# State-space tables built ahead of the fifth frame tile, nine load slots in place of five, and a layer norm set between frame tiles, in a two-layer streaming encoder on eight cores

## The chip, the cores and the metric

The kernel runs as one program on all eight NeuronCores of one Trainium2 chip. Each core computes 256 of 2048 prompt frames and, redundantly, the 32 sample frames. The metric is the device time in microseconds of the slowest core. Engines are named TensorE (PE), VectorE (DVE), ScalarE (ACT), GpSimd (POOL) and SyncE (SP); SP only issues DMAs here, and ScalarE's queue issues some too.

## The reference, cut to what matters

```python
# D_MODEL 1024, SEQ 2048, DEC_SEQ 32, 32 SSM groups of 16 channels and 64 states, CHUNK 64, WINDOW 128
for layer in range(2):
    shift, scale, gate = split(c @ w_ada[layer] + b_ada[layer], 3)
    h = rms_norm(x, norm_g[layer]) * (1.0 + scale) + shift
    if layer == 0:
        q, k, v, g_a, u, g_s = split(h @ w_in_even)
        o_a = sliding_window_attention(rope(q), rope(k), v, sinks)      # own chunk and the two before
        o_s = ssm_branch(u, h0, ...)                                     # below
        out = concat([o_a * silu(g_a), o_s * silu(g_s)]) @ w_out_even
    else:
        b, c_g, hv, g_c = split(h @ w_in_odd)
        out = (silu(g_c) * b * short_conv(c_g * hv)) @ w_out_odd
    x = x + gate * out
y = rms_norm(x, final_g)

def ssm_branch(u, h0, ...):              # per group and state, complex
    abar = exp(dt * a);  bb = (abar - 1) / a * b
    h[t] = abar * h[t-1] + bb @ u[t]     # over all frames of the sequence
    y[t] = real(c @ h[t]) + d * u[t]
    a, gl = split(gelu(y) @ w_glu + b_glu);  return a * sigmoid(gl)
```

## The kernel before

The state of the state-space layer (SSM) at a core's first own frame depends on all frames ahead of it. Instead of exchanging states, each core takes 2048 frames that end with its own (zeros where the sequence has not begun), in 16 **frame tiles** of 128, and computes only the SSM input u for them: the norm's scale and the modulation are folded into the weights (`fold_w`, 4 x 512 KB, lying in `late`), so a frame tile needs only a product with the folded weights, a factor per frame from the mean square, and a bias row. Everything else (q, k, v, gates, attention, layer 1) is computed for the 296 own frames and 480 key frames alone.

All matrix products of weights are done in three passes (`three`: high x high, high x low, low x high). So each tile of frames or weights is loaded to a `raw` slot, rounded by ScalarE (high part), and the rest is made by a GpSimd subtraction of 1024 columns (low part). Work of a frame tile t, by engine: SP loads ("cols", t); ScalarE `round_frames(t)` (which waits for the tile five earlier to be through TensorE) and `square_frames(t)`; GpSimd the split; VectorE `sum_squares(t)` (three adds; its last one frees the raw slot) and `frames_out(t)` (scale and bias from PSUM to `ut`); TensorE `frames_tile(t)`, 24 matmuls of 512 columns, and for every four tiles `mean_squares(g)`, after which VectorE and GpSimd (`inverse_roots(g)`) make the factors; ScalarE's queue `move_frames(t)`, a DMA that lays the rows as chunk rows in `u_rows`. Four moved tiles make a block b: `turn_inputs(b)` transposes it, `turned_inputs(b)` copies it out of PSUM, `chunk_states(b)` multiplies it with the B-power tables, VectorE's `turn_states(b)`, GpSimd's `add_turned(b)` and VectorE's `recurrence(b)` carry the state through it.

Tables: VectorE builds cos/sin tables (`tables`), the powers of a times b (`b_powers(0)`, `(1)`), and half of the powers of a times c (`c_powers`); GpSimd `a_powers`, `c_first` and the other half of `c_powers` (three operations for each half). TensorE turns them (`b_powers(n)`, eight banks) and forms the Toeplitz rows (`toeplitz_rows(m)`); ScalarE copies them (`set_inputs`, `set_toeplitz`), and stores them to a DRAM scratch (`store_outputs`, four DMAs; `store_toeplitz`, eight DMAs of 512 packets each), from where they are loaded later ("intra", "cout"). The upper triangle of the scratch is cleared by SP with two writes of 1 MB.

The modulation vectors come from 48 loads ("ada", i), used by TensorE in pairs (`ada_pair(n)`), eight loads to a part; after each part VectorE and ScalarE copy rows out (`gather`), TensorE turns them (`ada_turn`, "the turn"), and VectorE adds the bias (`set_mod`). Part 1 (the second turn) gives the shift that `bias_row` multiplies with `fold_w`.

Every engine's order is written out by hand, and each runs its list in order. Loads come in the one order `LOADS` through a ring of `NRAW` = 5 slots: load n waits until load n - 5 has been used. PSUM banks 0 to 6 go round over the uses listed in `order()`, each waiting for what frees the one before in its bank. Weight tiles (`DENSE`) go through six split buffers (`NPAIR`); a frame tile's split parts lie in two of these and in `hh`/`hl`, the place of the layer's normed input. The norm of layer 0 (`square(0, k)`, `add_squares(0, k)`, `norm_sums(0)`, `mean(0)`, `inverse_root(0)`, `diagonal(0)`, `norm_rows(0)`, then `scale(0, k)` and `shift(0, k)` for eight column blocks k) runs after all frame tiles. Its input xw lies in `late`, over the Toeplitz rows `kt_rows` and the folded weights.

## Time and profile before

| | us |
|---|---|
| median of 3 runs | 663.89 |
| lowest, highest | 663.51, 681.17 |
| the profiled execution | 667.95 |
| its span on the slowest core (core 2) | 666.1 |
| spans of the eight cores | 651.9 to 666.1 |
| busy in that span: TensorE, VectorE, GpSimd, ScalarE | 515.1, 333.5, 291.3, 203.0 |

Terms are read against the profiled execution and its span; the median of the runs is the time that a change is measured by.

### The profile page before, as it was taken

The numbers are of one execution on the slowest core, as the hardware profiler recorded it, in microseconds if no ns is written. First come the engines' busy times: TensorE is split into PE (matmuls) and PEld (weight loads), VectorE is DVE, ScalarE is ACT, GpSimd is POOL, SyncE is SP. The second block draws the span as 40 slices with busy tenths as digits, with TensorE's granted clock in tenths as the row PEclk, the third lists the DMA queues.
The fourth block names the chain that finished last, engine by engine and source line by source line (L and its number), as shares of the span: only waits on it lengthen the run. The fifth ranks groups of instructions, "written<-read, shape, count | busy, mean of one in ns | idle before, by whom it ended". The sixth has DMA issues, their size and how long they took to land.

```text
span 666.1 us, 9138 instructions; the slowest of 8 cores (651.9 to 666.1 us)
## 1 busy us (share of the span) xinstructions
PE 515.1 (77%) x3574; PEld 430.3 (65%) x3574; DVE 333.5 (50%) x665; ACT 203.0 (30%) x381; POOL 291.3 (44%) x200
## 2 busy tenths in 40 slices
PE   2486537978396977193994989999696999999992
PEld 0164323867286856093794786777594889999891
DVE  6797508991257639910286307735226214332512
ACT  2421240243111144122131345614333434334420
POOL 1082554340140572543248102104373677878760
PEclk9998778978677978697787999869797899999996
DMA  8942470757708163502520874313573556543302
GB/s 230 295 149 94 129 217 12 148 159 183 117 27 234 19 126 95 176 31 69 159 91 6 279 223 144 109 64 137 211 243 136 190 190 226 158 182 137 122 1 84
DMA packets 35614, 93.26 MB, mean 140 GB/s; under 512 B 7076, under 2 KB 14020, under 8 KB 35172
## 3 DMA queue, kind: packets, MB, share of 16 engines
q1 hardware_dynamic: 23584, 80.76, 37.0%
q10 hardware_dynamic: 11988, 11.93, 8.7%
q8 instruction: 28, 0.46, 0.3%
q14 instruction: 14, 0.11, 0.1%
HBM read 81.65 MB, written 6.77 MB: 133 GB/s over the span
## 4 chain that ended last, share of the span: by engine, by line
PE 48%; DVE 11%; POOL 4%; DMA 3%; issue 3%; ACT 1%; POOLq 0%; DVEq 0%; SPq 0%; ACTq 0%
PE banks L455 12%; PE banks L456 11%; PE banks L457 11%; PE banks L779 3%; PE banks L439 3%; PE banks L641 2%; DVE ts L1578 2%; DVE ssm L1528 2%; DVE hl L1585 2%; POOL pair L1214 1%; DMA raw<-in_ada 1%; DMA raw<-ssm_scratch 1%; PE banks L525 1%; PE banks L553 1%; PE banks L669 1%
## 5 line engine op out<-in xcount | busy, mean ns | idle before, releaser
L1214 POOL TENSOR_TENSOR pair<-raw,pair 128x1024 fp32r<-128x1024 f32 x66 | 157.5, 2407 | 112.8 <-ACT pair L823 112.6
L455 PE MATMUL banks<-hh,pair 128*128 128x288 f32 (+3 forms) x488 | 154.2, 316 | 13.9 <-DVE hl L1592 7.0
L456 PE MATMUL banks<-hl,pair 128*128 128x288 f32 (+3 forms) x488 | 150.4, 308 | 0.0
L457 PE MATMUL banks<-hh,pair 128*128 128x288 f32 (+3 forms) x488 | 149.6, 307 | 0.0
L455 PEld LDWEIGHTS banks<-hh,pair 128*128 128x128 f32 x488 | 96.0, 197 | 31.5 <-issue 12.7
L456 PEld LDWEIGHTS banks<-hl,pair 128*128 128x128 f32 x488 | 96.6, 198 | 0.4
L457 PEld LDWEIGHTS banks<-hh,pair 128*128 128x128 f32 x488 | 96.3, 197 | 0.3
L823 ACT ACTIVATE pair<-raw 128x1024 fp32r<-128x1024 f32 x66 | 67.5, 1052 | 39.0 <-DMA raw<-in_dense 32.0
L439 PE MATMUL banks<-raw,vecs 128*2 128x512 f32 x192 | 33.4, 776 | 46.7 <-DMA raw<-in_ada 46.7
L455 PE MATMUL banks<-pair,hh 128*128 128x512 f32 (+1 forms) x120 | 44.9, 374 | 6.9 <-POOL hl L1265 4.0
L1265 POOL TENSOR_TENSOR hl<-raw,hh 128x1024 fp32r<-128x1024 f32 x9 | 21.3, 2363 | 52.9 <-ACT hh L996 52.8
L456 PE MATMUL banks<-pair,hh 128*128 128x512 f32 (+1 forms) x120 | 43.7, 364 | 0.0
L457 PE MATMUL banks<-pair,hl 128*128 128x512 f32 (+1 forms) x120 | 43.5, 362 | 0.0
L1265 POOL TENSOR_TENSOR pair<-raw,pair 128x1024 fp32r<-128x1024 f32 x7 | 18.4, 2630 | 51.1 <-ACT pair L996 51.1
L439 PEld LDWEIGHTS banks<-raw,vecs 128*2 128x2 f32 x192 | 2.8, 82 | 57.5 <-issue 57.5
L553 PE MATMUL banks<-ssm,xin_g 128*64 128x64 f32 (+1 forms) x512 | 23.2, 276 | 18.5 <-DVE ssm L1490 18.1
L553 PEld LDWEIGHTS banks<-ssm,xin_g 128*64 128x64 f32 x512 | 22.7, 190 | 19.1 <-DVE ssm L1490 18.6
L455 PEld LDWEIGHTS banks<-pair,hh 128*128 128x128 f32 x120 | 23.7, 198 | 14.2 <-POOL hl L1265 4.9
L1666 DVE SCALAR_TENSOR_TENSOR late<-banks,mod,late 128x32 f32<-128x32 f32 (+2 forms) x32 | 10.4, 365 | 42.6 <-PE banks L457 42.6
L1247 POOL TENSOR_TENSOR ssm<-ssm 128x512 f32<-128x512 f32 (+1 forms) x10 | 10.8, 1080 | 47.6 <-DVE ssm L1507 47.6
L455 PE MATMUL banks<-pair 128*128 128x512 f32 x56 | 23.7, 423 | 7.9 <-DVE frames_mem L1464 4.3
L834 ACT ACTIVATE ts<-late 128x480 f32<-128x480 f32 (+2 forms) x24 | 11.7, 497 | 57.0 <-DVE late L1666 24.3
(237 smaller groups left out, 937.6 us busy)
## 6 DMA issues: line engine op xcount, KB each, us to landing
raw<-in_dense SPq DMA_DIRECT2D x66, 512.0 KB, 4.3
raw<-in_ada SPq DMA_DIRECT2D x48, 512.0 KB, 5.4
raw<-in_cols SPq DMA_DIRECT2D x16, 512.0 KB, 6.1
u_rows<-frames_mem ACTq DMA_DIRECT2D x16, 256.0 KB, 5.5
raw<-ssm_scratch SPq DMA_DIRECT2D x8, 512.0 KB, 5.7
late<-in_fold SPq DMA_DIRECT2D x4, 512.0 KB, 8.9
ssm_scratch<-xin_g SPq DMA_DIRECT2D x2, 1024.0 KB, 10.4
raw<-in_glu SPq DMA_DIRECT2D x4, 512.0 KB, 4.2
```

The lines of the kernel that those rows point to most:

```text
L439: mm = pe.matmul(group(ada_bank, 2 * odd + h), c_in[:, 2 * m + odd, :], w[:, 512 * h:512 * h + 512], start=(m == 0), stop=(m == 3))
L455: pe.matmul(o, ah, bh, start=first_, stop=False)
L456: pe.matmul(o, ah, bl, start=False, stop=False)
L457: return pe.matmul(o, al, bh, start=False, stop=last_)
L553: mm = pe.matmul(o[HD * gg:HD * gg + HD, i * n:(i + 1) * n], xin[:, r, at, HD * gg:HD * gg + HD], uT[:, 2 * at + gg, 0:n], start=True, sto ...
L641: mm = pe.matmul(o[0:nq, 256 * a + at:256 * a + at + n], q[rows, h % HPK, c0:c0 + nq], keys, start=t >= 2, stop=True, skip_group_check=True)
L779: mm = pe.matmul(o[:, 0:N], w[:, k, part * P:(part + 1) * P], yT[:, k, :], start=(k == 0), stop=(k == 3))
L823: act.activation(parts(n % NPAIR)[0], slot(("dense", n)), ACT.Copy).then_inc(E["rounded"], 1)
L1214: pool.tensor_tensor(lo, slot(("dense", n)), hi.bitcast(F32), ALU.subtract)\
L1265: pool.tensor_tensor(lo, slot(("cols", t)), hi.bitcast(F32), ALU.subtract).then_inc(E["x_split"], 1)
L1528: dve.tensor_tensor_scan(wk[2 * r + 1][:, 0:NQ * n], coef[:, 0:NQ * n], wk[2 * r][:, 0:NQ * n], 0.0, ALU.mult, ALU.add).then_inc(E["scanne ...
L1578: dve.scalar_tensor_tensor(out=sq[:, k % 2, cols], in0=source(l)[:, k, cols], scalar=gscale[:, l, k, s:s + 1], in1=o[:, cols], op0=ALU.mul ...
```

## The change

It touches the order of the lists, the slots and a few places in memory; the arithmetic is the same.

- Loads: eight ada loads, then frame 0, and the next ada loads in between (8, 9 behind frame 0; 10 to 13 behind frame 1; 14, 15 behind frame 2). Frames 7 to 10 (`WIDE`) get four slots of their own in the place of `fold_w`, open once the bias row is done; all other loads go through the ring of five.
- VectorE makes two products ahead of `tables()`, so that GpSimd's `a_powers` can start there. `b_powers(0)` comes ahead of `sum_squares(1)`, `b_powers(1)` behind it, then `c_powers` ahead of the sum of frame 3. GpSimd does `c_first` and all `c_powers` behind the splits of frames 0 to 2.
- TensorE: bias row, B powers and Toeplitz rows directly behind frame tile 3; then tiles 4 to 15 with the turned inputs and states in between, the norm of layer 0 between tiles 12 and 14, `values()` ahead of the chunk states 2, ada pairs 8 to 10 each one place or two later.
- `kt_rows` moves from `late` to partitions 96 to 111 of `u_rows`. The clearing writes only the upper triangle, from a small `zeros` tile (64 rows x 32 groups x 48 or 112 columns, that is, two DMAs of 2048 packets of 192 and 448 B). `store_toeplitz` moves from ScalarE's to SP's queue, behind frame 12.
- `turned_inputs(0)`, `(1)`, `(2)` go from VectorE to ScalarE. "v" becomes the first dense load.

```diff
-DENSE = ([f"u{i}" for i in range(4)] + ["k", "v"] + ...
+DENSE = (["v"] + [f"u{i}" for i in range(4)] + ["k"] + ...
...
-    seq = [("ada", i) for i in range(10)] + [("cols", 0), ("cols", 1)]
...
+    seq = [("ada", i) for i in range(8)]
+    for t in range(NTILE):
         seq.append(("cols", t))
+        seq += [("ada", i) for i in ((8, 9), (10, 11, 12, 13), (14, 15), ())[min(t, 3)]]
...
+            def clear_upper():
+                sp.wait_ge(E["filled"], 5)
+                for half, m in enumerate((48, 112)):
+                    rows = slice(HD * half, HD * half + HD)
+                    sp.dma_start(scratch[0].rearrange("p (g m) -> p g m", g=GROUPS)[rows, :, 0:m],
+                                 zeros[rows, 0:m].unsqueeze(1).to_broadcast([HD, GROUPS, m])).then_inc(E["zeroed"], 16)
...
+                elif kind == "cols":
+                    sp.wait_ge(*filled("brow"))
...
             mean_squares(0)                 # TensorE
-            frames_tile(4)
             ada_turn(1)
             bias_row()
-            frames_tile(5)
-            mean_squares(1)
-            for t in (6, 7, 8):
-                frames_tile(t)
-            mean_squares(2)
             for n in range(8):
                 b_powers(n)
             for m in range(4):
                 toeplitz_rows(m)
+            frames_tile(4)
+            frames_tile(5)
+            mean_squares(1)
+            frames_tile(6)
+            frames_tile(7)
+            turn_inputs(0)
+            frames_tile(8)
+            mean_squares(2)
+            chunk_states(0)
             frames_tile(9)
...
+            mean_squares(3)
+            frames_tile(12)
             chunk_states(1)
...
             norm_sums(0)
+            frames_tile(13)
             norm_rows(0)
+            frames_tile(14)
+            frames_tile(15)
             turn_inputs(2)
+            values()
             chunk_states(2)
...
+            project("k", 0, W)
+            project("q0")
             ada_pair(8)
...
+            project("q1")
             ada_pair(9)
...
+                elif t == 8:                # ScalarE
+                    set_inputs()
+                    set_toeplitz()
                 elif t == 9:
+                    store_outputs()
+                    for n in range(4):
+                        move_frames(n)
...
+                elif t == 13:
+                    for k in range(4):
+                        square(0, k)
+                    move_frames(10)
+                    move_frames(11)
...
+            a_powers()                      # GpSimd
...
+                if t == 0:
                     c_first()
+                elif t in (1, 2):
+                    for part in range(3):
+                        c_powers(t - 1, part)
+                if t in (4, 7, 11):
+                    inverse_roots((4, 7, 11).index(t))
...
+            b_powers(0)                     # VectorE
             sum_squares(1)
-            b_powers(0)
+            b_powers(1)
...
+            diagonal(0)
+            frames_out(13)
+            scale(0, 0)
+            scale(0, 1)
+            frames_out(14)
+            for k in (2, 3, 4):
+                scale(0, k)
+            frames_out(15)
```

## Rows read from the trace of the kernel before

**Rows 1.** Table by windows: window, length, busy us (instructions) by engine, clock, DMA

```profile
217.20:239.10 21.90, 21.90 (x100) 18.12 (x99) 11.20 (x22) 3.53 (x6) 13.40 (x11) 1.00 0.17 32
266.70:306.40 39.70, 25.18 (x176) 22.29 (x176) 18.16 (x29) 6.71 (x10) 16.62 (x10) 0.83 0.32 101
306.40:338.90 32.50, 21.46 (x236) 18.52 (x240) 7.93 (x19) 6.31 (x11) 12.41 (x10) 0.68 0.45 147
358.60:666.10 307.50, 274.56 (x1868) 239.55 (x1868) 117.97 (x262) 116.00 (x254) 150.40 (x87) 0.91 0.45 154
```

**Rows 2.** Timeline of TensorE: start, us, line, operation, count [idle before, releaser]

```profile
99.28 1.87 PE L448 MATMUL banks<-vecs,late 128*128 128x4 f32 x8 [11.33 <-ACT late L864]
101.42 8.76 PE L485 MATMUL banks<-late,mod 128*128 128x512 f32 x16 [0.27 <-DVE mod L1424]
...
184.21 6.59 PE L553 MATMUL banks<-ssm,xin_g 128*64 128x64 f32 x128 [12.03 <-DVE ssm L1490]
...
210.90 5.32 PE L553 MATMUL banks<-ssm,xin_g 128*64 128x64 f32 x128 [5.30 <-DVE ssm L1490]
...
281.16 1.89 PE L439 MATMUL banks<-raw,vecs 128*2 128x512 f32 x8 [14.47 <-DMA raw<-in_ada]
...
317.01 1.88 PE L439 MATMUL banks<-raw,vecs 128*2 128x512 f32 x8 [10.67 <-DMA raw<-in_ada]
...
333.02 5.81 PE L553 MATMUL banks<-ssm,xin_g 128*64 128x68 f32 x128 [0.43 <-issue]
...
358.58 1.84 PE L448 MATMUL banks<-vecs,frames_mem 128*128 128x4 f32 x8 [5.40 <-DVE frames_mem L1416]
```

**Rows 3.** Timeline of ScalarE and its queue, 150 to 180 us

```profile
151.86 0.56 ACTq L953 DMA_DIRECT2D ssm_scratch<-ssm  x1
...
153.18 5.30 ACTq L953 DMA_DIRECT2D ssm_scratch<-kvr  x2
...
164.63 12.22 ACTq L972 DMA_DIRECT2D ssm_scratch<-late  x8
176.95 1.06 ACT L996 ACTIVATE hh<-raw 128x1024 fp32r<-128x1024 f32 x1 [13.07 <-issue]
```

**Rows 4.** Timeline of VectorE, up to 84 us

```profile
21.68 0.17 DVE L1439 COPY small<-small 128x16 f32<-128x16 f32 x1
...
33.80 2.21 DVE L1691 TENSOR_SCALAR small<-small 128x16 f32<-128x16 f32 x1
...
51.02 0.69 DVE L1673 TENSOR_TENSOR raw<-raw 128x512 f32<-128x512 f32 x1
...
52.42 1.08 DVE L1727 TENSOR_TENSOR ssm<-ts,ssm 128x896 f32<-128x896 f32 x1
...
75.63 2.03 DVE L1674 TENSOR_TENSOR raw<-raw 128x256 f32<-128x256 f32 x1
```

**Rows 5.** Timeline of GpSimd, 30 to 90 us

```profile
33.60 4.71 POOL L1265 TENSOR_TENSOR pair<-raw,pair 128x1024 fp32r<-128x1024 f32 x2 [30.37 <-ACT pair L996]
...
72.70 2.35 POOL L1265 TENSOR_TENSOR hl<-raw,hh 128x1024 fp32r<-128x1024 f32 x1 [7.72 <-ACT hh L996]
```

**Rows 6.** DMA issues: name, count, KB each, median us from issue to landing

```profile
raw<-in_dense SPq DMA_DIRECT2D x66, 512.0 KB, 4.3
...
u_rows<-frames_mem ACTq DMA_DIRECT2D x16, 256.0 KB, 5.5
```

**Rows 7.** Timelines of VectorE (scans) and GpSimd (adds) at two recurrences

```profile
196.11 6.63 DVE L1528 TENSOR_TENSOR_SCAN ssm<-coef,ssm 128x1024 f32<-128x1024 f32 x2 [2.70 <-issue]
...
217.04 1.29 POOL L1247 TENSOR_TENSOR ssm<-ssm 128x512 f32<-128x512 f32 x1 [16.45 <-DVE ssm L1507]
```

**Rows 8.** Table by windows: the scaling, and k, v and q0

```profile
251.20:265.70 14.50, 11.33 (x149) 8.90 (x149) 13.88 (x34) 6.94 (x16) 2.85 (x2) 0.87 0.30 96
282.90:306.40 23.50, 23.44 (x172) 22.15 (x168) 3.35 (x12) 4.28 (x7) 7.08 (x4) 0.94 0.13 45
```

**Rows 9.** Timelines of ScalarE and GpSimd behind q0

```profile
306.38 1.67 ACT L876 ACTIVATE ts<-banks 32x296 f32<-32x296 f32 x4 [12.35 <-PE banks L457]
308.12 0.81 POOL L1256 TENSOR_TENSOR ts<-ts,kvr 128x296 f32<-128x296 f32 x1 [8.89 <-ACT ts L876]
```

More of the change, by code:

```diff
@@ L90, in loads, with slots @@
     return seq
+def slots():
+    at, held, count, ring = {}, {}, {}, 0
+    for what in LOADS:
+        if what[0] == "cols" and what[1] in WIDE:
+            s = NRAW + WIDE.index(what[1])
+        else:
+            s, ring = ring % NRAW, ring + 1
+        count[s] = count.get(s, 0) + 1
+        at[what] = (s, count[s], held.get(s))
+        held[s] = what
+    return at
 LOADS = loads()
-AT = {what: n for n, what in enumerate(LOADS)}
+AT = slots()
 VEC = {}
@@ L114, in order, with inputs, states @@
     uses = []
-    state = {"u": 0, "x": 0}
-    def turns(b):
+    state = {"x": 0}
+    def inputs(b):
         out = [(f"ut{b}_{a}", ("u_turned", 4 * b + a + 1)) for a in range(4)]
-        if b == NB - 1:
-            out.append(("uts", ("us_turned", 1)))
+        return out + ([("uts", ("us_turned", 1))] if b == NB - 1 else [])
+    def states(b):
+        out = []
         for h in range(4 if b == NB - 1 else 2):
@@ L1746, in _ @@
             dve.wait_ge(E["brow_set"], 1)
[L1747 to L1748 removed]
+            for t in range(4):
+                frames_out(t)
             for t in (5, 6, 7):
                 sum_squares(t)
[L1751 to L1760 removed]
```

276 lines of the change are left out of this document (137 added, 139 removed).

## The prediction, made before the changed kernel was run

> **What bounds the kernel now.** I read the table by windows first, because the share of busy time differs from stage to stage. From 358.6 us on TensorE is busy 274.6 of 307.5 us, and the change touches nothing there; before that it is busy 25.2 of 39.7 and 21.5 of 32.5 us [rows 1]. So the question is how early the unchanged tail can start. TensorE's timeline then names its waits: 11.3 us ahead of the second turn of the modulation rows, 12.0 us ahead of the first chunk states, 5.3 us ahead of the second, 14.5 and 10.7 us ahead of the ada pairs 8 and 9, 5.4 us ahead of the third turn [rows 2]. The waits for VectorE are really waits for ScalarE's queue: before the 12.0 us wait, ScalarE had spent 12.2 us issuing eight stores of the Toeplitz rows, with the next frame tile queued behind [rows 3]. A wait also slows what follows: the 128 chunk-state matmuls take 6.59 us after the long wait and 5.32 after the shorter one [rows 2], and the granted clock is 0.83 and 0.68 in the two stretches with the waits at the pairs, that is, in part its 1.2 GHz level, against 1.00 in the unbroken tiles 12 to 15 [rows 1].
>
> **Part 1: frames 0 to 3 and the tables.** VectorE and GpSimd exclude each other on two-input SBUF work: a 16-column VectorE operation, 0.17 us alone, takes 2.21 us while GpSimd subtracts for 4.71 us, and in the square sums of frame 3 one VectorE operation gets through per GpSimd operation of 2.35 us [rows 4, 5]. The change puts the GpSimd tables (c_first, and two c_powers of three 1024-column operations each) straight behind frames 0, 1 and 2, against VectorE's own tables. The Trainium skill says the same of both directions ("SBUF — State Buffer", section "Who interferes with whom"): a pair of ports is locked for a whole instruction, so work moved next to VectorE's doesn't overlap. The row agrees; it speaks against this edit.
> The rest of this part, step by step. a_powers now collides with the cos/sin tables, which end at 21.9 us [rows 4]; the same small operations stretched by 1.0 us when both ran, for the whole I take 1.5, less the slack of 0.8 to the ada pair that the gather waits for, plus 0.5 for the two products moved ahead: with it the fold ends at some 34.0 instead of 32.8. Setup, the sum of frame 0, and the powers cost VectorE 2.7 + 1.5 + 0.9 + 2.7 + 2.5 us; one block of b_powers is 6 x 1.08 [rows 4] = 6.5; a square sum is 0.69+0.43+0.29 = 1.4 [rows 4]. GpSimd holds two subtractions and the first c_powers, five 1024-column operations of 2.35 [rows 5], and c_first with 512 columns, some 13 us, until 48. 34.0 + 13 + VectorE's own 18.2 is 65.2; about 1 us overlaps. So: square sum 0 at 50, powers done at 56, b_powers(0) 62.7, square sum 1 at **64**. (Without exclusion it would end at 53.) Here is the new wait: ada 11 waits for the slot of frame 0 (50) and frame 2 for the slot of frame 1 (64), because b_powers(0) now stands ahead of that sum. A load lands 4.3 us after its issue [rows 6], rounding is 1.1 [rows 3], splitting 2.4: frame tile 2 runs from 72.4 to 80, where it ran at 49.9. Frame 3 follows at 82.8 to 88.5. VectorE still has the square sum 2, c_powers(0) and (1) of three 1024-column operations each (1.2 apiece, by the 896-column 1.08), the gather of 1.4 and square sum 3, in turns with five GpSimd operations: 95.6. Mean squares, turn and bias row (0.9 + 1.9 + 8.8 [rows 2]) end at **107.3**, now 110.2. So the late slots and the exclusion eat nearly all that leaving frame 4 and the 11.3 us wait out of this part gives.
>
> **Part 2: B powers and Toeplitz.** frames_out 0 to 3 free the banks (to 112). The four late slots open with the bias row, so frames 7 and 8 land at 111.8 and 113.6; ScalarE reaches set_inputs after rounding 8 and squaring 7, at 116.3. Eight copies of 512 columns at 0.6 (half the rounding's 1024) and the Toeplitz matmuls behind them: frame tile 4 starts at **125.5**. At 162.7 the old kernel had the same tables and tiles 0 to 8 done; five tiles at 22.0/4 = 5.5 us [rows 1] put the old one at an equivalent 135.2, so the change is 9.7 us ahead here. The clearing of the scratch is now 4096 packets under 512 B on SP instead of two plain 1 MB writes. The trace shows no such transfer; nearest are the eight stores of 512 packets each, also 4096, at 12.2 us [rows 3], and the two of 2048 in all at 5.3, that is, 10.6 for 4096. It starts behind frame 6 at 83.5 and SP must be free at 107.3, so 12 us are hidden by a cover of 24; at nothing for the old form's 0.9 us, the same. The Toeplitz stores move from ScalarE's to SP's queue: there they hold frames 13 to 15 from 127.4 to 139.6, which are wanted after 188: nothing, and ScalarE is rid of 12.2 us.
>
> **Part 3: frames 4 to 11.** GpSimd's inverse_roots(1) stands behind the split of frame 7 and waits for the mean squares after tile 5 (137.7), so split 8 ends at 141.6. On ScalarE the square of frame 8 is followed by store_outputs (four stores, from 151.9 to 158.5 now, 6.6 us [rows 3]) and only then by the moves of frames 0 to 3. Those land 5.5 us after issue [rows 6]: 157.5. Tiles 6 and 7 are over at 148.8, so TensorE waits 8.7 us. Behind it: turn_inputs(0) to 161.3, tile 8, mean squares at 168.5 (waiting for the sum of frame 11, whose square is queued behind the turned copies, now ScalarE's), chunk states 0 to 175, tiles 9 to 11 to 191.7, turn_inputs(1) to **195.5**.
>
> **Part 4: frames 12 to 15 with the norm.** The third mean squares need frame 15's sum. The chain: recurrence(0) (two scans of 6.6 us together beside a GpSimd subtraction, behind four adds of 1.3 [rows 7]) ends at 187.5, frames_out(9), move 9, rounding 13, squares and adds of the layer 0 norm in turns with splits 13 to 15, and square 15 at 206.8. TensorE idles 13 us, to 209. Then tile 12, chunk states 1 (222), norm sums, tile 13 (229.3), a wait for diagonal to 235.1, norm rows, tiles 14 and 15 (249.1). The scaling of eight column blocks, 1.7 us each (14.5 us together, with TensorE busy 11.3 of it [rows 8]), runs between the tiles instead of behind them and ends at **257**, where it ended at 265.7. TensorE has by then not done the chunk states 2 and sample inputs, 11 us, which used that time before.
>
> **Part 5: up to the third turn.** values (13.3 of the 23.4 us that k, v and q0 took [rows 8]) fills 257 to 270.5, chunk states 2 and sample inputs 11.2, k 5.5, q0 3.6: q0 is full at 291. Pair 8 moves behind q0 and its load lands at 287.7: the 14.5 us wait is gone, with the low clock after it. Pair 9 hangs on the same chain as now: q0 full, swap 1.7, rotation 1.7, split of q3 2.3, load 4.9, together the 10.7 us of the wait [rows 2, 9]. With k only 3.6 us ahead of q0, GpSimd is 1.6 late: 303.3. q1 now runs under it, so TensorE waits 7.7 instead of 10.7. From the start of pair 9 to the end of chunk states 3 it is now 338.8 - 317.0 = 21.8 us [rows 2]; q1 and pair 10, some 6.2, no longer stand in between: it ends at **319**, against 338.8. From there VectorE's chain to the third turn is 358.6 - 338.8 = 19.8 us as now; TensorE has 15.5 us of work in it, so that the pair 10 that moved behind is covered.
>
> **Sum.** 338.8 - 319.0 = 19.8 us. The profiled execution took 667.95 us (span 666.1), 4.1 over the median of 663.9: 648.1 less 4.1 is **644 us**. The bounds: part 1 runs with no exclusion (x_summed of frame 1 at 53 and 3 us less after) gives 14 us more; 15 us less if every VectorE operation there waits a full GpSimd one, or if the loops of parts 3 and 4 close later. 628 to 662.
>
> **Rivals.**
> (a) VectorE and GpSimd run mostly side by side in part 1: **630 us**. For it: copies and PSUM reads pass unhindered. Against it: what VectorE did beside GpSimd [rows 4, 5]. Chance 0.17.
> (b) The work comes early but the in-order queues of frames 8 to 15 give it back: the 13 us wait ahead of the third mean squares becomes 26, since squares, moves, splits and adds now stand in one queue each on ScalarE and GpSimd: **657 us**. For it: two of the present waits (12.0, 5.3) are of that kind. Against it: the moved Toeplitz stores. Chance 0.24.
> (c) Slower: the 4096 small packets of the clearing hold SP, with frames 7 and 8 behind them, and every tile behind those. It decides from 24 us on. At four times the row price, 49 us, tile 4 is 25 us late: **669 us**. Against it: TensorE needs nothing from that queue before 107. The Trainium skill ("DMA: Bandwidth & Descriptors", section "Specifications") has transfers under 512 B fall below line rate through a read-modify-write; at an estimated double of the row's price the cover is over by 0.6 us. Chance 0.07.
> (d) The low clock stays on through single tiles between waits (tiles at 10.2 us for 5.5: five of them cost the gain): 668 us. Against it: 5.3 us for the second chunk states right behind a 5.3 us wait [rows 2]. Chance 0.03.
> The forecast has 0.49. About 2% is what a measurement of this kernel can tell from no change: 650.6 and 677.2 are the bounds. Faster by over 2%: (a), and most of the forecast, 0.64; within: (b) and the rest, 0.31; slower by over 2%: 0.05. The range, 628 to 662, leaves out (c), (d) and the ends.
>
> **What would show it.** Right: frame tile 2 not before 70 us; bias row ending near 107; tile 4 near 125; a wait of 8 to 10 us ahead of the first turned inputs, and one of over 10 ahead of the third mean squares; no wait at pair 8 and 6 to 9 us at pair 9; chunk states 3 ending 15 to 25 us earlier; the same 307 us behind the third turn. Wrong: any of these off by over 5 us, above all GpSimd operations that don't stretch VectorE's, or a tail that slows as it starts earlier.

## The result, and the profile of the changed kernel

The kernel after takes 672.97 us (median of 4 runs, 669.07 to 682.29) against 663.7 us; the ratio is 1.0111, interval 1.0064 to 1.0157. It is 1.1% slower, by the interval not by chance but by less than the 2% from which a change is called slower here; 644 us was forecast. The profiled execution took 669.07 us, with a span of 667.3 us on core 6. (Comparisons here leave out executions in which one die ran disturbed; cores 6 and 7 had a somewhat lower clock in the profile after, so the main times below are also given as medians over the eight cores of a profiled execution.)

TensorE's timeline after, the rows that answer to [rows 2]; idle time before a row stands in brackets:

```profile
92.97 1.85 PE L488 MATMUL banks<-vecs,late 128*128 128x4 f32 x8
95.09 8.82 PE L525 MATMUL banks<-late,mod 128*128 128x512 f32 x16 [0.27 <-DVE mod L1487]
...
163.28 3.79 PE L565 MATMUL banks<-ident,u_rows 64*128 64x64 f32 x32 [12.33 <-DMA u_rows<-frames_mem]
...
203.45 0.40 PE L516 MATMUL banks<-ones,sums_masks 128*128 128x1 f32 x2 [0.52 <-DVE sums_masks L1744]
208.65 0.58 PE L516 MATMUL banks<-ones,sums_masks 128*128 128x1 f32 x2 [4.80 <-DVE sums_masks L1744]
213.84 0.59 PE L516 MATMUL banks<-ones,sums_masks 128*128 128x1 f32 x2 [4.61 <-DVE sums_masks L1744]
215.23 0.59 PE L516 MATMUL banks<-ones,sums_masks 128*128 128x1 f32 x2 [0.80 <-DVE sums_masks L1744]
...
266.36 0.45 PE L495 MATMUL banks<-pair,hh 128*128 128x128 f32 x1 [3.50 <-DVE hl L1652]
...
292.12 5.84 PE L593 MATMUL banks<-ssm,xin_g 128*64 128x64 f32 x128
...
312.67 1.04 PE L479 MATMUL banks<-raw,vecs 128*2 128x512 f32 x8 [0.40 <-DMA raw<-in_ada]
...
329.80 1.88 PE L479 MATMUL banks<-raw,vecs 128*2 128x512 f32 x8 [12.63 <-DMA raw<-in_ada]
...
365.03 1.84 PE L488 MATMUL banks<-vecs,frames_mem 128*128 128x4 f32 x8 [4.11 <-DVE frames_mem L1479]
```

The reader sees what the change was meant to do: the 11.3 us wait ahead of the bias row is gone, so is the 14.5 us wait at pair 8 (0.4 now). New ones stand in other places: 12.3 us ahead of the first turned inputs, 10.7 us in four pieces at mean squares 3, and pair 9's wait has grown from 10.7 to 12.6 us. The third turn of the modulation, from which the rest is unchanged, begins at 365.0 instead of 358.6 us.

The table by windows after (window, length, busy us and instructions by engine, granted clock, DMA): the scaling, values(), up to q0, up to the fourth turned inputs, and the tail, to be laid beside [rows 1, 8]:

```profile
245.20:266.30 21.10, 17.66 (x80) 14.61 (x79) 14.78 (x36) 7.74 (x17) 0.00 (x0) 0.70 0.12 25
266.36:292.19 25.83, 25.83 (x122) 25.71 (x124) 0.69 (x1) 5.87 (x9) 11.62 (x5) 0.50 0.53 156
292.19:312.30 20.11, 20.09 (x201) 17.98 (x200) 15.31 (x15) 5.94 (x8) 11.54 (x7) 0.90 0.22 72
312.30:339.50 27.20, 13.77 (x106) 10.84 (x106) 9.48 (x24) 6.41 (x12) 15.49 (x10) 0.65 0.47 165
365.00:667.30 302.30, 267.91 (x1868) 234.65 (x1868) 117.47 (x262) 116.33 (x254) 150.57 (x87) 0.92 0.47 156
```

The second row is the one to stop at. values(), 120 matmuls of 128 columns, keeps TensorE busy without a gap for 25.83 us, at a granted clock of 0.50: its 1.2 GHz level, from first to last. In the kernel before the same 120 matmuls took 13.51 us at 1.00, on every one of the eight cores; after, 25.83 us on every one. A busy engine is here an engine at half speed, which the share of busy time doesn't show. The scaling, 14.5 us before [rows 8], takes 21.1 us, now that it stands between frames 14 and 15.

Where the lead goes, as medians over the eight cores (before / after): TensorE ends mean squares 3 at 215.7 / 214.2, the norm rows at 245.5 / 242.6; VectorE ends the scaling at 264.2 / 262.8; VectorE's rotation product of q1 is out at 323.8 / 317.2; the last scan ends at 345.7 / 351.0; the third turn's matmuls begin at 355.9 / 361.3, and VectorE's addition that sets the result ends at 362.6 / 367.9; last instruction 656.4 / 663.8. So the change is 1.5 to 3 us ahead up to the norm, and 6.6 ahead at q1, since pair 8's wait is gone; between q1 and the last scan 12 us are lost.

### The profile page after: what moved, and what is told of

Same layout as the page of the kernel before. It is cut to its first block, busy times and chain, and to the rows that moved or that the text cites. A ratio compares the mean times of both kernels' runs of the same rounds, so it can differ in the third digit from the quotient of the medians.

```text
span 667.3 us, 9150 instructions; the slowest of 8 cores (656.3 to 667.3 us)
## 1 busy us (share of the span) xinstructions
PE 528.5 (79%) x3574; PEld 445.0 (67%) x3574; DVE 329.7 (49%) x653; ACT 208.2 (31%) x393; POOL 291.2 (44%) x200
## 4 chain that ended last, share of the span: by engine, by line
PE 54%; DVE 24%; DMA 7%; POOL 5%; issue 4%; ACT 2%; ACTq 1%; SPq 0%; DVEq 0%; POOLq 0%
PE banks L495 12%; PE banks L496 12%; PE banks L497 12%; DVE ssm L1595 4%; PE banks L823 2%; PE banks L479 2%; DVE ssm L1574 2%; DMA u_rows<-frames_mem 2%; PE banks L682 2%; PE banks L593 2%; DVE ts L1418 2%; PE banks L551 1%; DMA raw<-in_cols 1%; PE banks L525 1%; DVE raw L1740 1%
## 5 line engine op out<-in xcount | busy, mean ns | idle before, releaser
L1275 POOL TENSOR_TENSOR pair<-raw,pair 128x1024 fp32r<-128x1024 f32 x66 | 159.7, 2439 | 140.6 <-ACT pair L867 140.6
L495 PE MATMUL banks<-hh,pair 128*128 128x288 f32 (+3 forms) x488 | 151.7, 311 | 15.9 <-DVE hl L1659 9.1
L497 PE MATMUL banks<-hh,pair 128*128 128x288 f32 (+3 forms) x488 | 147.9, 303 | 0.0
L495 PEld LDWEIGHTS banks<-hh,pair 128*128 128x128 f32 x488 | 94.1, 193 | 31.0 <-issue 10.4
L497 PEld LDWEIGHTS banks<-hh,pair 128*128 128x128 f32 x488 | 94.6, 194 | 0.2
L495 PE MATMUL banks<-pair,hh 128*128 128x512 f32 (+1 forms) x120 | 55.3, 461 | 17.6 <-POOL hl L1327 14.1
L496 PE MATMUL banks<-pair,hh 128*128 128x512 f32 (+1 forms) x120 | 53.0, 441 | 0.0
L497 PE MATMUL banks<-pair,hl 128*128 128x512 f32 (+1 forms) x120 | 52.9, 441 | 0.0
L495 PEld LDWEIGHTS banks<-pair,hh 128*128 128x128 f32 x120 | 31.9, 266 | 24.9 <-POOL hl L1327 16.4
L496 PEld LDWEIGHTS banks<-pair,hh 128*128 128x128 f32 x120 | 32.1, 267 | 4.3 <-issue 0.5
L497 PEld LDWEIGHTS banks<-pair,hl 128*128 128x128 f32 x120 | 31.6, 264 | 4.3
L495 PE MATMUL banks<-pair 128*128 128x512 f32 x56 | 24.7, 441 | 9.0 <-POOL pair L1327 9.0
L1327 POOL TENSOR_TENSOR hl<-raw,hh 128x1024 fp32r<-128x1024 f32 x6 | 15.0, 2501 | 31.2 <-ACT hh L1036 31.1
L890 ACT ACTIVATE hh<-ts,mod 128x32 fp32r<-128x32 f32 (+2 forms) x32 | 12.7, 449 | 50.1 <-DVE ts L1645 50.1
L1299 POOL TENSOR_TENSOR mean_sq<-mean_sq,half_exp 128x4 f32<-128x4 f32 x4 | 4.6, 1144 | 51.7 <-DVE mean_sq L1750 51.7
```

Of the source, the lines that this page charges most:

```text
L495: pe.matmul(o, ah, bh, start=first_, stop=False)
L496: pe.matmul(o, ah, bl, start=False, stop=False)
L497: return pe.matmul(o, al, bh, start=False, stop=last_)
L1275: pool.tensor_tensor(lo, slot(("dense", n)), hi.bitcast(F32), ALU.subtract)\
L1327: pool.tensor_tensor(lo, slot(("cols", t)), hi.bitcast(F32), ALU.subtract).then_inc(E["x_split"], 1)
```

## The experiments

Fifteen kernels in all. "Values" is the time from the first to the last of the 120 matmuls. "Third turn" is, from here on, the end of VectorE's addition that sets the result of the third turn (6.7 us behind the start of the turn's matmuls in the kernels before and after, down to 1.3 in e11, so the two are not interchangeable). These and "end" are medians over the cores of the profiled execution; the ratio is to the kernel before, run beside it on the same chip (where no interval could be given, single times stand instead; before had a median of 666.5 to 667.4 beside them).

| kernel | values us | third turn | end | ratio, or times |
|---|---|---|---|---|
| before | 13.5 | 362.6 | 656.4 | 1 |
| after | 25.8 | 367.9 | 663.8 | 1.0111 (1.0064 to 1.0157) |
| e1 after, matmuls ahead of values | 13.5 | 353.7 | 650.5 | 0.9889 (0.9838 to 0.9939) |
| e2 after, v back behind k | 13.5 | 349.2 | 647.6 | 0.9820 (0.9781 to 0.9859) |
| e3 after, pair 9 later | 25.8 | 357.3 | 655.1 | 0.9927 (0.9898 to 0.9957) |
| e4 after, moves first | 25.8 | 367.5 | 663.6 | 1.0107 (1.0063 to 1.0151) |
| e5 e2 with e3 | 13.5 | 344.0 | 642.2 | 0.9741 (0.9699 to 0.9784) |
| e6 e5, matmuls in three waits | 13.5 | 342.9 | 641.4 | 0.9731 (0.9662 to 0.9800) |
| e7 e5, norm behind the tiles | 25.8 | 350.5 | 647.9 | 656.0 |
| e8 before, pairs 8 to 10 later | 25.2 | 347.1 | 644.1 | 653.6, 654.0 |
| e9 after, e1 with e3 | 13.5 | 346.9 | 641.0 | 0.9760 (0.9649 to 0.9872) |
| e10 e8, matmuls ahead of values | 13.6 | 336.3 | 632.6 | 0.9711 (0.9628 to 0.9793) |
| e11 e7, matmuls ahead of values | 13.6 | 335.5 | 632.0 | 0.9751 (0.9686 to 0.9816) |
| e12 e5, turned inputs 2 first | 24.7 | 356.0 | 656.4 | 0.9973 (0.9917 to 1.0029) |
| e13 e11, turned inputs 2 interleaved | 13.5 | 339.2 | 631.5 | 646.1 |
| e14 e13, pair 11 later | 13.5 | 339.8 | 635.0 | 0.9779 (0.9709 to 0.9849) |
| e15 e10, pair 11 later | 13.6 | 335.0 | 631.4 | 0.9581 (0.9542 to 0.9621) |

### e1: 512-column matmuls in the wait ahead of values()

```
 o = take(pe, "v")
+for n in (8, 10, 12, 14):
+    pe.wait_ge(E["h_lo"], n)
+    for _ in range(4):
+        pe.matmul(o[:, :], w[0][:, 0, :], parts(pair_of(INDEX["v"]))[0][:, 512:1024], start=True, stop=True)
 pe.wait_ge(E["h_lo"], 16)
```

> Kernel after plus sixteen matmuls of 512 columns in the wait ahead of values(), four behind each of the marks h_lo 8, 10, 12, 14; their result is overwritten. Theory A (short matmuls keep the granted clock at 1.2 GHz): after's TensorE is at 1.2 GHz from 262 us on and stays there through all of values() (120 matmuls of 128 columns, 25.8 us, always busy) and chunk_states(2), until 296 us, although it is never idle; 512-column matmuls ahead of it bring the clock up first, values() falls to 13 to 15 us, starts up to 3 us later, and the third turn and the end come 7 to 10 us earlier: 663 to 666. Rival B (the clock follows something that the fillers don't change, such as time since the waits): values() stays at 25 us and the time is 672 to 676. Rival C (values() is not on the path, the load of modulation pair 9 is): values() shrinks, the wait ahead of pair 9 grows from 12.6 to over 20 us, time 672.

TensorE of this kernel (core 3), the same places, first by windows, then the added matmuls and pair 9:

```profile
246.00:265.40 19.40, 19.40 (x94) 16.09 (x93) 12.69 (x32) 8.38 (x17) 1.55 (x1) 0.89 0.14 27
265.25:278.76 13.51, 13.51 (x123) 13.43 (x123) 0.69 (x1) 4.26 (x7) 10.32 (x5) 1.00 0.89 279
278.76:296.90 18.14, 18.14 (x205) 16.13 (x208) 13.74 (x15) 5.89 (x8) 11.99 (x7) 1.00 0.25 75
```

```profile
259.88 5.53 PE L656 MATMUL banks<-pair 128*128 128x512 f32 x16
...
314.74 1.89 PE L479 MATMUL banks<-raw,vecs 128*2 128x512 f32 x8 [13.39 <-DMA raw<-in_ada]
```

The same 120 matmuls take 13.51 us at 1.00, 12.3 us less. The added ones, 5.5 us, cost little: values() starts 1.8 us behind the end of the scaling instead of 0.1 (medians), and since the scaling ended 1.7 us earlier in this run, at 262.9 us in both kernels. The third turn comes 14.2 us earlier, the ratio falls by 0.022, some 15 us. Theory A holds for values(), by more than it promised; rivals B and C are out: values() did not stay long, and the wait at pair 9 is 12.3 us, 12.1 in the kernel after (medians).

### e2: v back behind k

```
-DENSE = (["v"] + [f"u{i}" for i in range(4)] + ["k"] +
+DENSE = ([f"u{i}" for i in range(4)] + ["k", "v"] +
...
-            values()
             chunk_states(2)
...
             project("k", 0, W)
+            values()
             project("q0")
```

> Kernel after with the old place and load order of v: u0 to u3, k, v; values() behind project k, chunk_states(2) straight behind turn_inputs(2); both modulation pairs keep their new places. Theory A (values() pays for running first, at 1.2 GHz): k's 480-column matmuls bring the clock to 2.4 GHz ahead of values(), which then takes 11 to 14 us instead of 25.8; from the end of the scaling (262.8) to q0's end takes 36 to 42 us instead of 51; time 662 to 667. Rival C (load of pair 9 sets the end of this stretch whatever comes before): the wait ahead of pair 9 grows by what values() gives back, time 671 to 674.

values() takes 13.5 us here without any added matmul: TensorE had sample inputs and k, with 512 and 480 columns, directly ahead of it. Ratio 0.982, 19 us faster than the kernel after, more than expected, though TensorE idles 9.6 us (core 2) ahead of chunk_states(2). One reason for the surplus stands at pair 9: its wait is 5.2 us here and 12.1 in the kernel after (medians). So this run changes two things at once, and e1 is the one that prices values() alone.

### e3: pair 9 behind the fourth block

```
-            ada_pair(9)
             turn_inputs(3)
             chunk_states(3)
+            ada_pair(9)
```

> Kernel after with one line moved: ada_pair(9) behind chunk_states(3). Theory D (the fourth block's turn and states, and with them the recurrence and the third turn of the modulation, stand behind a weight load that they don't need): the wait of 12.6 us goes, turn_inputs(3) starts straight behind q1, the last scan ends some 11 to 14 us earlier (351 to 338 or so) and the third turn 8 to 12 us earlier; time 661 to 665. Rival E (the load of pairs 9 to 11 or ga0's weights come too late for the third turn anyway): TensorE waits for pair 9 or 10 behind chunk_states(3), third turn less than 3 us earlier, time 670 to 673.

```profile
310.98 3.76 PE L565 MATMUL banks<-ident,u_rows 64*128 64x64 f32 x32
...
318.82 5.49 PE L593 MATMUL banks<-ssm,xin_g 128*64 128x68 f32 x128 [0.46 <-DVE ssm L1557]
324.25 1.04 PE L479 MATMUL banks<-raw,vecs 128*2 128x512 f32 x8
...
328.87 1.89 PE L479 MATMUL banks<-raw,vecs 128*2 128x512 f32 x8 [3.58 <-DMA raw<-in_ada]
...
333.99 1.89 PE L479 MATMUL banks<-raw,vecs 128*2 128x512 f32 x8 [3.23 <-DMA raw<-in_ada]
```

The turned inputs follow q1 without a wait. Of the 12.6 us, 3.6 and 3.2 come back as waits for pairs 10 and 11 (core 2; 5.6 to 9.8 us in all on the eight cores). The last scan ends 10.7 us earlier, the third turn 10.6; ratio 0.018 lower. Theory D holds.

### e4: moves ahead of the table stores

```
-                    store_outputs()
                     for n in range(4):
                         move_frames(n)
+                    store_outputs()
```

> Kernel after with frame moves 0 to 3 issued ahead of the four stores of the output tables on ScalarE's queue. Theory F (what stands ahead of turn_inputs(0) on the in-order queue is the wait): the moves are issued 7.6 us earlier, TensorE's wait of 12.3 us ahead of turn_inputs(0) falls to about 5, and mean squares 2 come 4 to 7 us earlier; the sums ahead of mean squares 3 take part of it, so the third sum's gain is 2 to 6 us, time 667 to 671. Rival G (the slow issue, 1.6 us a move, belongs to DMA traffic and not to the place): no gain, 673.

TensorE's turned inputs start at 156.8 instead of 163.3 us (core 6 in both), and the wait ahead of them is 9.4 instead of 14.8 us (medians of the cores; on core 6 10.0 and 12.3), shorter as theory F said, but not the 5 us that it expected. But ScalarE now stood 16.5 us in its four stores instead of 7.6, the roundings of tiles 10 and 11 behind them, and by the sum of frame 11 most of the 6.5 us was gone: mean squares 2 ended at 173.0 against 174.1, mean squares 3 at 214.5 against 214.2 (medians). The expected 2 to 6 us did not come: the queue only changed whom it kept waiting.

### e5: e2 and e3 together

> The edits of the second and the third experiment together: v back behind k, and ada_pair(9) behind chunk_states(3). Theory D (waits ahead of work that doesn't need them add up along one chain): in the second experiment TensorE still waited 5.9 us for pair 9 and the last scan ended at 332.3 (median of the cores); without it 326 to 328, and time 648 to 652, ratio 0.972 to 0.978. Rival E: pairs 10 and 11 or ga0 come too late for it and take the wait over, the third turn stays at 349 and the ratio at 0.982.

Ratio 0.9741, third turn 344.0, 5.2 us before e2's: the expected size. On TensorE 8.1 us of wait for pair 11 now stand behind the fourth block (core 0).

### e6: matmuls in three other waits of e5

```
+            keep_clock("u2", 24)
             frames_tile(2)
...
+            keep_clock("ut0_0", 24)
             turn_inputs(0)
```

and eight each between the second and third sums of mean squares 3.

> The fifth experiment's kernel plus 512-column matmuls with overwritten results in three waits of TensorE: 24 ahead of tile 2, 24 ahead of turn_inputs(0), 8 and 8 between the sums of mean squares 3. Theory A says that the stretches at 1.2 GHz that begin in these waits (56 to 76, 151 to 171, 200 to 220 us) shorten or go: tiles 2 and 8 take 5.6 us instead of 7.3 and 7.7, tile 12 5.6 to 6 instead of 8.7. Whether that moves the end is another matter: 4 to 6 us less if TensorE sets the order there (ratio 0.965 to 0.970), nothing if ScalarE's and VectorE's chains of roundings and sums set it (ratio as the fifth experiment's, within 0.003), which I hold likelier for the first two and open for the third.

The mean granted clock rose (0.88 to 0.90 on six cores, where e5 has that on four), but the matmuls behind the waits got no faster to speak of: tile 2 took 8.0 us as in e5, tile 8 7.6 for 7.8, tile 12 7.3 for 7.7, where 5.6 to 6 was expected. The reason is when the added matmuls ran. On core 0 the first 24 were over 5.6 us ahead of tile 2, the second 24 were over 9.6 us ahead of the turned inputs; they filled the head of the wait and not its end. Mean squares 3 ended at 213.1 instead of 213.6, the third turn moved 1.1 us, and the ratio is e5's within its interval. So e6 does not tell what a full clock would be worth in these places. Its added matmuls were over early; those of e1 wait for one mark of the scaling after the other and last until values() begins, and only those paid.

### e7 and e8: the norm put back; the kernel before with three lines moved

e7 puts the squares of layer 0, their sums, mean, diagonal and all scaling behind tile 15 again (for PE: `frames_tile(13..15)`, `norm_sums(0)`, `norm_rows(0)`), and with them, on ScalarE, the moves 13 to 15 and `turned_inputs(2)` ahead of the shifts. e8 is the kernel before, with pairs 8 and 9 later and pair 10 moved along with them:

```
-            ada_pair(8)
             project("k", 0, W)
             values()
             project("q0")
-            ada_pair(9)
+            ada_pair(8)
             project("q1")
-            ada_pair(10)
             turn_inputs(3)
             chunk_states(3)
+            ada_pair(9)
+            ada_pair(10)
```

> The fifth experiment's kernel with layer 0's norm put back behind the frame tiles: squares, their sums, the mean, the diagonal and all scaling behind tile 15, as in the kernel before. In the kernel after, the scaling took 20.2 us (its steps stood between frames_out(14) and (15), held up by tiles 14 and 15) where before it took 14.3. Theory H (the interleaving bought nothing): scaling begins up to 6 us later and ends within 2 us of the fifth experiment's 258; ratio within 0.004 of it. Rival I (the norm move is where the change gains): it ends 5 to 9 us later, ratio 0.008 to 0.014 higher.

> Kernel before with two lines of TensorE's order moved and nothing else: ada_pair(8) behind q0, ada_pair(9) behind chunk_states(3). Its waits of 14.5 and 10.7 us stood ahead of k and q1. Theory D: k starts at 267 instead of 283, q1 ends near 303, the last scan at 325 to 330 and the third turn at 344 to 350 instead of 362.6: time 648 to 655, ratio 0.974 to 0.984, so that the early part of the change is worth less than this. Rival E (SyncE's loads follow the use of the slots, and come no earlier): ratio 0.990 or more.

e7: TensorE ends mean squares 3 at 207.5 instead of 213.6 us; so the norm's squares on ScalarE and their sums on GpSimd, which stand between the roundings and splits of the last tiles, together cost the third mean squares 6 us. The scaling ends at 264.3, 4.6 later than e5's, but TensorE ends k 11.7 us earlier, at 270.5, above all since its wait ahead of chunk_states(2) is 0.7 us instead of 9.5; then q0 comes 6.0 later. The reason is in e8 just as well. Its TensorE (core 3), the stretch up to k and then values(), and the row where values() begins:

```profile
250.80:271.30 20.50, 17.54 (x176) 13.95 (x176) 18.75 (x42) 9.68 (x19) 6.42 (x6) 0.91 0.47 146
274.90:299.70 24.80, 24.80 (x116) 24.80 (x117) 11.22 (x18) 0.71 (x1) 11.27 (x5) 0.50 0.27 85
```

```profile
274.90 0.47 PE L455 MATMUL banks<-pair,hh 128*128 128x128 f32 x1 [3.63 <-POOL pair L1214]
```

A wait of 3.6 us for v's split, and all of values() runs at 1.2 GHz again: in the kernel before, with only three pairs moved. Even so e8's three moved lines give 15.5 us at the third turn and 2% of the time (653.6 and 654.0 us). The last scan (330.2) and the turn are where theory D had them, but TensorE ended q1 only at 306.9 instead of 303, with values() 11.7 us longer than before.

### e9: the kernel after with e1 and e3

> Kernel after, in its own order, with both suspected costs taken out at once: the first experiment's 512-column matmuls ahead of values() and the third's ada_pair(9) behind chunk_states(3). If the two are separate terms of one chain, their ratios add: 1.0111 - 0.0222 - 0.0184 = 0.9705, some 647 us, and the third turn lies near 343 (after 367.9), close to where my forecast of 644 had the kernel. If one cost stands behind the other and takes it over, the ratio stays at 0.980 to 0.990.

Third turn 346.9, 21.0 us earlier than after; one by one they gave 14.2 and 10.6. They add up to 85%; where the rest went is not shown, but 7.1 us of wait for pair 11 stand behind the fourth block (core 3 of this run). The ratio, 0.976 (0.965 to 0.987), holds the expected 0.9705.

### e10 and e11: the same matmuls ahead of values() in e8 and e7

```
+o = take(pe, "v")
+for _ in range(16):
+    pe.matmul(o[:, 0:W], hh[:, 0, 0:P], hh[:, 1, 0:W], start=True, stop=True)
 w = split_chunk("v")
-o = take(pe, "v")
```

> Kernel before with ada_pair(8) behind q0, ada_pair(9) behind chunk_states(3), and 16 matmuls of 480 columns with an overwritten result in the wait for v's split ahead of values(). In the eighth experiment that wait was only 3.6 us, but the granted clock fell at 273 and stayed at 1.2 GHz until 300 us, through all of values() and q0 (29.8 us for 144 matmuls). Theory A: with the matmuls in the wait the clock stays at 2.4 GHz, values() and q0 take 17 us, q1 and the third turn come 10 to 13 us earlier; ratio 0.960 to 0.968, which nothing of the change is needed for. Rival B: no difference to the eighth experiment, 653.8 us, ratio 0.981. Rival E: pairs 10 and 11 take over half of it: 0.970 to 0.975.

> The seventh experiment's kernel (norm behind the frame tiles, v behind k, pair 9 late) with the same 16 matmuls in the wait ahead of values(). There mean squares 3 came 6 us earlier than with the norm between the tiles (207.7 against 213.8) and k 5 us earlier, but 5.9 us were lost by q0, with the clock at 1.2 GHz from 269 to 300 us. Theory A: q0 ends near 293 instead of 307, third turn near 338 instead of 350.5, ratio 0.955 to 0.965, the fastest so far: then it is the clock in values() that made the old place of the norm look slower. Rival I (the norm between the tiles is worth its place by itself): ratio 0.974 or more.

values() is back at 13.6 us on all cores but two of e10. The third turn comes 10.8 us earlier in e10 than in e8, 15.0 earlier in e11 than in e7. The ratios fell less than expected (0.971 and 0.975), and their intervals are wide; the two kernels can't be told apart (336.3 and 335.5, 632.6 and 632.0). That answers what this part of the change is worth: with the same order behind q0 and the same clock in values(), the tables, slots and early tiles give under 1 us at the third turn.

### e12: the copies of turned inputs 2 ahead of five roundings (in e5)

```
-            round_to("u0", 4)
             turned_inputs(2)
+            round_to("u0", 4)
```

> The fifth experiment's kernel with turned_inputs(2) ahead of the five roundings of round_to(u0, 4) on ScalarE. TensorE waited 9.6 us there for ScalarE's copies of the turned inputs, ahead of chunk_states(2). Theory F (order on the in-order queue): the copies end 5 us earlier, chunk_states(2) too, and sample inputs then wait 1 to 3 us for the splits of u0 to u3: gain 2 to 5 us, ratio 0.967 to 0.971. Rival: the splits take all of it, and a wait behind chunk_states(2) lowers the clock for values(): ratio 0.974 to 0.985.

The copies end 5.0 us earlier (260.7 for 265.7), TensorE's wait ahead of chunk_states(2) is 4.7 us instead of 9.4. Then k and values() catch up with GpSimd's splits. On core 5, where values() begins:

```profile
282.86 0.42 PE L497 MATMUL banks<-hh,pair 128*128 128x480 f32 x1
284.36 0.35 PE L495 MATMUL banks<-pair,hh 128*128 128x128 f32 x1 [1.08 <-POOL pair L1274]
```

1.1 us of wait here (medians of the cores: values() from 280.9 to 305.1, 24.7 us), and the third turn is 12 us later than e5's. A local gain of 5 us became a loss of 2.3%: k ended 3.1 us earlier than in e5, and values() alone took 11.2 us more.

### e13 to e15: where the rest of the lead goes

e13 sets the four copies of turned_inputs(2) one behind each of shift(0, 1) to shift(0, 4). e14 and e15 move `ada_pair(11)` behind `project("q3")` in e13 and e10.

> The eleventh experiment's kernel with the four copies of turned_inputs(2) set one by one between shift(0, 1) and shift(0, 4) on ScalarE, instead of all four ahead of the first shift. Theory F (in-order queue of ScalarE): the 3.3 us wait of VectorE in the scaling goes, the scaling takes 14 to 15.5 us instead of 18.7 and ends near 259 instead of 262.7, q0 3 to 4 us earlier. Theory J (the third turn is set by the load of pair 11, not by TensorE's work): the end moves by less than 2 us all the same, since the wait for pair 11 grows. Theory K (no such bound): third turn at 332, ratio 0.006 below the eleventh's.

> The thirteenth experiment's kernel with ada_pair(11) behind q2 and q3 too. Theory J: the wait of 6 to 8 us for its load is covered by q2 and q3 (7.0 us), and the third turn comes 5 to 8 us earlier than in the eleventh (335.5 to about 328 to 330), ratio 0.008 to 0.012 lower. Rival: ScalarE's gather for the third turn now stands ahead of q2's swap and holds the rotation of q2, and q3's; gain below 3 us.

> The tenth experiment's kernel (before, two pairs later, matmuls in the wait ahead of values()) with ada_pair(11) behind q2 and q3. Theory J says 5 to 7 us earlier at the third turn (336.3 to about 330), ratio 0.008 to 0.010 lower than the tenth's. If it then ties with e14, the change's tables, load slots and norm are worth nothing measurable even with all three costs out; if e14 is 3 to 5 us faster, the lead of the early part reaches the end once the pairs no longer stand in its way.

e13 missed: the scaling ended 0.7 us earlier, not 4, and the copies came 8 us later, so that TensorE stood 8.4 us ahead of chunk_states(2) (e14, core 3); q0 was 4.7 later. What lengthens the scaling from 14.3 to over 17 us in these kernels is therefore not settled. In e14 and e15 pair 11's wait is all but gone, and the turn's matmuls begin 3.7 and 6.4 us earlier (333.1 for 336.8, 328.4 for 334.8, medians), but the addition that ends the turn hardly moved (339.8 for 339.2, 335.0 for 336.3). TensorE of e15 (core 3), around it:

```profile
311.12 1.90 PE L439 MATMUL banks<-raw,vecs 128*2 128x512 f32 x16
...
319.81 1.04 PE L439 MATMUL banks<-raw,vecs 128*2 128x512 f32 x8
...
330.48 1.84 PE L448 MATMUL banks<-vecs,frames_mem 128*128 128x4 f32 x8 [2.87 <-DVE frames_mem L1418]
...
335.79 0.61 PE L455 MATMUL banks<-hh,pair 128*128 128x296 f32 x1 [3.47 <-POOL pair L1216]
```

The turn now waits for VectorE's chain behind the scans, and the gate projection behind it for a split. The addition stood behind that chain in e10 already: on core 3 VectorE copies the turn's rows out at 326.4 us in e10 and at 328.9 in e15, and the addition ends 8 us later in both, behind the gate products that stand ahead of it in VectorE's list. Theory J is right about pair 11's wait and wrong about its worth. e14 also carries e13's 8.4 us of wait, so it and e15 don't compare the two early parts. Still e15 is the fastest of all: 0.9581 (0.9542 to 0.9621), some 639 us, four lines of order and 16 matmuls in the kernel before. Its lead over e10 in the ratio, 0.013, is larger than its 1.3 us at the third turn or the 1.2 us at the end would give; the two were run on different occasions and e10's interval is wide.

## Why the prediction was wrong

**Part 1 held.** Tile 2 ran from 71.2 to 78.5 us (72.4 to 80 forecast), tile 3 from 80.3 to 86.0, the sum of frame 3 was out at 92.5 (95.6), the bias row ended at 103.9 (107.3). VectorE's small operations beside GpSimd's are long again (these two have two inputs each; the rows that the prediction quoted for two-input work, a COPY and a TENSOR_SCALAR [rows 4], have one):

```profile
38.27 0.17 DVE L1761 TENSOR_TENSOR small<-small,vecs 128x16 f32<-128x16 f32 x1
38.48 2.27 DVE L1762 TENSOR_TENSOR small<-small 128x16 f32<-128x16 f32 x1
```

**Part 2 held.** Tile 4 started at 124.4 (125.5). The clearing kept SyncE's queue for 5.2 us, less than the 12 taken, behind cover; rival (c) is out.

**Part 3 was off by 7.4 us.** TensorE waited 12.3 us for the moves instead of 8.7 (the median of the cores is 14.8), turn_inputs(1) ended at 202.9 instead of 195.5. The four moves alone kept the queue for 6.6 us, where the sum had only a landing time. e4 shows that turned inputs which start 6.5 us earlier are worth nothing here.

**Part 4: the scaling ended at 266.2 instead of 257.** Mean squares 3 were over at 215.8, not 209; e7 gives 6 us to the norm's squares and their sums between the roundings and splits. TensorE's idle time there was 10.7 us, near the forecast 13 and not rival (b)'s 26: the lateness came in with part 3. Then norm rows ended 8 us later than in the sum, and the scaling stood still for tile 14. VectorE's timeline:

```profile
247.47 0.48 DVE L1523 TENSOR_SCALAR frames_mem<-frames_mem,vecs 128x512 f32<-128x512 f32 x1
252.95 0.75 DVE L1531 SCALAR_TENSOR_TENSOR frames_mem<-banks,mean_sq,frames_mem 128x512 f32<-128x512 f32 x1 [5.00 <-PE banks L497]
```

**Part 5 holds the step that failed most: "values (13.3 of the 23.4 us that k, v and q0 took) fills 257 to 270.5".** It took 25.8 us. The sum carried a duration from a place where k's 480-column matmuls had run just ahead of it to a place behind the waits around the scaling. e1 gives the price of this term, 14 us at the third turn, with nothing else changed. Rival (d) had the mechanism, with a chance of 0.03, but looked for it in the frame tiles and argued against it from the 5.32 us of the second chunk states [rows 2]. That row was itself in part at the low level: the granted clock over it is 0.71, and e1 did the same 128 matmuls in 3.95 us at 1.00. **The second: "TensorE waits 7.7" at pair 9.** It waited 12.6 us, and 13.4 in e1, where values() was fast, so this is a miss of its own. The load came 17.5 us after q0 was full instead of the 12.3 of the sum. GpSimd around and behind q0's end (312.3 us), for [rows 9]:

```profile
307.32 3.22 POOL L1275 TENSOR_TENSOR pair<-raw,pair 128x1024 fp32r<-128x1024 f32 x1 [1.43 <-ACT pair L867]
311.38 2.31 POOL L1317 TENSOR_TENSOR ts<-ts,kvr 128x480 f32<-128x480 f32 x1 [0.84 <-ACT ts L925]
317.08 1.19 POOL L1320 TENSOR_TENSOR kvr<-ts 128x480 f32<-128x480 f32 x1 [3.39 <-DVE ts L1670]
318.23 2.34 POOL L1275 TENSOR_TENSOR pair<-raw,pair 128x1024 fp32r<-128x1024 f32 x1
...
322.65 4.63 POOL L1275 TENSOR_TENSOR pair<-raw,pair 128x1024 fp32r<-128x1024 f32 x2
```

With values() no longer between k and q0, k's rotation and q0's meet on GpSimd. It waits 3.4 us for VectorE's part of k's rotation, which VectorE reaches only behind the scans of the third block and the small operations after them, at 316.3 us. Then it finishes k's rotation and q0's, with two splits of 2.3 us in between, until the load is issued at 325.0; in the kernel before there was one split. The sum had allowed 1.6 us for all that. e2, where values() stands between k and q0 again, fits that: 5.2 us of wait.

**The account at the third turn** (core 6 against the sum): 9.2 us late at the end of the scaling, 12.5 more in values(), 0.4 less up to q0, 5.2 more up to pair 9's start, 0.3 less behind it: 26.2 us. The tail took 302.3 instead of 307.5 us on these cores, which leaves 21.0 = 669.1 - 648.1. (This core is one of the two with the lower clock. By the medians of the eight cores the change was 1.4 us ahead at the end of the scaling, where the sum had 8.7, so the same step is 7.3 us there.) The median missed the forecast by 29 us; e5, which changes only where values() and pair 9 stand, comes to 649.5 us and takes back 23.5 of them. The forecast held up to tile 7 and was 9 us late by the scaling; 17.7 of the 26.2 us lie in two terms whose sizes had been read in another surrounding. The range was stated as 628 to 662; the two sizes given for it, 14 and 15 us around 644, make 630 to 659; the 672.97 us measured lies outside either.

## What to carry to other kernels

A matmul stretch that is moved must be costed again for the clock at its new place: put the long matmuls first behind a wait, or fill the wait up to its end, and check the granted clock of the stretch, since a busy share of 100% hides it. An instruction that waits for a load belongs behind everything on its engine that doesn't need it; that gave 10.6 us for one line, more than the whole rebuilt early part. And an early lead on an engine that does not set the order is worth nothing: e4 moved TensorE's first turned inputs by 6.5 us and neither the third mean squares nor the end.

## What the hardware showed that was not expected

values() had two durations and little between: 13.5 us at a granted clock of 1.00 or 24 to 26 us at 0.50 to 0.55, on all eight cores alike (in e10 two cores had 14.3 and 15.1, with 0.81 granted in part of it). Behind waits of 3.5 to 3.7 us (after), 3.6 us (e7, e8) and 1.1 to 1.8 us (e12) it was the long one, though TensorE was then busy throughout; with 16 long matmuls in the wait, or with sample inputs and k directly ahead, the short one. The Trainium skill ("TensorE: Matmul & The Clock Gate", section "What's actually happening") says that activity releases the throttle, so that a long unbroken stretch of matmuls soon has the full clock; by that, values() would have taken little more than 13.5 us behind its wait. In this trace it doesn't hold: 25.8 us without a gap stayed at the lower level, and the measurement decides.

Where the level changes tells more. By windows, with TensorE (PE) busy throughout, first e1 (core 3) from the turned inputs to the end of values():

```profile
256.19:260.40 4.21, 4.21 (x35) 4.10 (x35) 3.93 (x11) 1.57 (x5) 0.00 (x0) 1.00 0.15 23
260.40:263.80 3.40, 3.40 (x9) 2.63 (x9) 2.98 (x8) 2.58 (x6) 0.00 (x0) 0.50 0.13 31
263.80:278.76 14.96, 14.96 (x129) 14.57 (x130) 0.69 (x1) 5.71 (x8) 11.72 (x5) 1.00 0.86 262
```

The kernel after (core 6), chunk_states(2) and what follows values():

```profile
292.19:296.30 4.11, 4.11 (x79) 4.11 (x80) 0.67 (x2) 1.06 (x1) 0.00 (x0) 0.50 0.02 4
296.30:303.74 7.44, 7.44 (x81) 6.31 (x78) 6.12 (x11) 0.00 (x0) 5.25 (x5) 1.00 0.00 0
```

The kernel before (core 2), pair 8 and k behind the 14.5 us wait:

```profile
281.16:285.60 4.44, 4.44 (x15) 2.31 (x16) 3.39 (x14) 0.00 (x0) 0.00 (x0) 0.50 0.02 4
285.60:289.60 4.00, 4.00 (x21) 3.45 (x19) 0.00 (x0) 0.00 (x0) 0.00 (x0) 1.00 0.00 0
```

e12 (core 6), values() from its start:

```profile
285.24:286.50 1.26, 1.26 (x11) 1.26 (x12) 1.26 (x1) 1.24 (x2) 1.26 (x1) 1.00 0.34 69
286.50:309.96 23.46, 23.46 (x112) 23.46 (x112) 10.14 (x18) 1.29 (x2) 8.00 (x5) 0.50 0.24 87
```

In e1 the clock fell although the wait was filled and TensorE had no gap at all: at 260.4 us, 0.5 us behind the 32 short matmuls of the turned inputs, and on all eight cores alike. In the kernel after it fell at the same place, within 0.9 us of the end of the turned inputs, on cores 6 and 7 ahead of it. In e1 it came back at 263.8 during the added 512-column matmuls, ahead of values(). So idle time in that wait is not what lowers the clock there, and what the added matmuls do is bring it back before the short ones begin. Behind a wait of 14.5 us, 512- and 480-column matmuls had it back 4.4 us after TensorE's first one, where values() behind 3.5 us never had it; in the kernel after it came back only 4.1 us into chunk_states(2), and those are short matmuls too. In e12 it fell 1.3 to 2.3 us after values() had begun (the eight cores). What it is about values() that keeps the level low, these runs don't show.

Issuing a DMA is not of fixed cost either: the four stores of the output tables kept ScalarE's queue 6.5 to 9.9 us on the eight cores of the kernel after and 13.9 to 16.5 us in e4, right behind four moves.
